# Every third expert row beside the top 16: a product on GpSimd and a sum on ScalarE in place of a dot on VectorE

### Which function is being tuned?

```python
def peer_block(t, w_q, key1, key2, down, up):      # t: tokens x 1024, the normed x2
    q = (t @ w_q).astype(jnp.float32).reshape(T, PEER_HEADS, 2, PEER_HALF)
    s1 = jnp.einsum('thd,nd->thn', q[:, :, 0], key1.astype(jnp.float32))
    s2 = jnp.einsum('thd,nd->thn', q[:, :, 1], key2.astype(jnp.float32))
    v1, i1 = lax.top_k(s1, PEER_TOPK)
    v2, i2 = lax.top_k(s2, PEER_TOPK)
    cand_s = (v1[..., :, None] + v2[..., None, :]).reshape(T, PEER_HEADS, PEER_TOPK * PEER_TOPK)
    cand_i = (i1[..., :, None] * N_KEYS + i2[..., None, :]).reshape(T, PEER_HEADS, PEER_TOPK * PEER_TOPK)
    best_s, pos = lax.top_k(cand_s, PEER_TOPK)
    expert = jnp.take_along_axis(cand_i, pos, axis=-1)
    gate = jax.nn.softmax(best_s, axis=-1)
    u = jnp.take(down, expert, axis=0)
    act = jax.nn.gelu(jnp.einsum('thed,td->the', u, t), approximate=False)
    vv = jnp.take(up, expert, axis=0)
    return jnp.einsum('the,thed->td', gate * act, vv)
```

### What does the change do?

In the slots that stand at marks 49 to 67, every third (nine for a prompt tile, eight for the first tile, nine also where the last tile runs alone) is no longer dotted by VectorE. GpSimd multiplies that row in place with the normed x2, after it has issued the gather seven slots later; ScalarE sums the product into `coef` and goes on as before.

```diff
+POOL_BACK = 7
+
+def shared_slots(t):
+    upto = slots_upto(t)
+    by_pool = list(range(upto[48] + 1, upto[67], 3))
+    return by_pool, [s for s in range(SLOTS) if s not in by_pool]
+
+SHARED = (shared_slots(0), shared_slots(1))
+by_pool, by_vector = ((lambda t, n=n: SHARED[min(t, 1)][n]) for n in range(2))
...
-        dotted = flag("dotted", SLOTS)
+        dotted = flag("dotted", len(by_vector(1)), len(by_vector(0)))
+        multiplied = flag("multiplied", len(by_pool(1)), len(by_pool(0)))
+        summed = flag("summed", len(by_pool(1)), len(by_pool(0)))
...
                     pool.indirect_dma_start(rows[:, g % RING, :], None, A["experts"],
                                             bass.IndirectOffsetOnAxis(expert[:, t % 2, s:s + 1], 0))\
                         .then_inc(row_in[g % RING].sem, 16)
+                    if s - POOL_BACK in by_pool(t):
+                        g = t * SLOTS + s - POOL_BACK
+                        r = g % RING
+                        pool.wait_ge(row_in[r].sem, 16 * (g // RING + 1))
+                        pool.tensor_tensor(down[:, r, :], down[:, r, :], tn_of(t), ALU.mult).then_inc(multiplied.sem, 1)
...
                     for s in slots:
-                        act.wait_ge(dotted.sem, dotted.due(t, s + 1))
+                        if s in by_pool(t):
+                            n, r = by_pool(t).index(s), (t * SLOTS + s) % RING
+                            act.wait_ge(multiplied.sem, multiplied.due(t, n + 1))
+                            act.activation(down[:, r, :], down[:, r, :], ACT.Copy, accum_out=coef[:, s:s + 1])\
+                               .then_inc(summed.sem, 1)
+                            act.wait_ge(summed.sem, summed.due(t, n + 1))
+                        else:
+                            act.wait_ge(dotted.sem, dotted.due(t, by_vector(t).index(s) + 1))
                         act.activation(coef[:, s:s + 1], coef[:, s:s + 1], ACT.Gelu).then_inc(gelued.sem, 1)
...
                 def dots(slots):
                     for s in slots:
+                        if s in by_pool(t):
+                            continue
```

### Where does the old version spend its time?

How to read it: one execution, slowest core, us unless ns; L and a number is a source line. 1 busy time by engine, 2 the same in 40 slices (tenths; PEclk the granted TensorE clock), 3 DMA queues, 4 the chain that set the end, 5 groups by cost and what they waited for, 6 DMA issues and landing times.

```text
span 3978.5 us, 43460 instructions
## 1 busy us (share of the span) xinstructions
PE 3053.6 (77%) x13880; PEld 1740.0 (44%) x13880; DVE 2887.4 (73%) x6010; ACT 1419.0 (36%) x4020; POOL 1533.8 (39%) x1323
## 2 busy tenths in 40 slices
PE   7999977778777877687778677867777778776556
PEld 4655645445453535263526353635353535352112
DVE  2221468688869886988698769976897788778775
ACT  2111133424433353335243524352435242523223
POOL 1333134333334433444244324432443244334554
PEclk9999989888898889898989898979987988888779
DMA  7234379998999999999989998999899989999998
GB/s 263 99 126 159 107 315 404 408 375 359 400 410 378 375 395 416 371 368 411 417 336 401 409 416 334 404 405 413 342 404 404 398 356 386 408 370 391 420 420 354
DMA packets 243305, 1424.83 MB, mean 358 GB/s; under 512 B 27763, under 2 KB 53107, under 8 KB 95606
## 3 DMA queue, kind: packets, MB, share of 16 engines
q0 software_dynamic: 170784, 1223.91, 76.1%
q1 hardware_dynamic: 61222, 180.44, 11.9%
q10 hardware_dynamic: 11072, 17.70, 1.3%
HBM read 1389.02 MB, written 34.17 MB: 358 GB/s over the span
## 4 chain that ended last, share of the span: by engine, by line
DVE 31%; PE 28%; DMA 13%; ACT 7%; issue 6%; POOL 1%; DVEq 0%; POOLq 0%; PEldq 0%; ACTq 0%
DVE ex_rows L1604 14%; PE mx_ps L1590 11%; DMA ex_rows<-experts,mx_expert 8%; PE mx_ps L1254 5%; DMA mx_xs<-w_q 3%; DVE mx_acc L1614 3%; DMA mx_ex<-w_out 2%; PE mx_ps L1032 2%; PE mx_ps L1039 1%; PE mx_ps L1237 1%; PE mx_ps L1035 1%; PE mx_ps L996 1%; POOL ex_rows L1549 1%; ACT ex_diag L1570 1%; DVE mx_pqb L1355 1%
## 5 line engine op out<-in xcount | busy, mean ns | idle before, releaser
L1549 POOL DMA_INDIRECT ex_rows<-experts,mx_expert x1152 | 1404.7, 1219 | 2064.3 <-PE mx_ps L1590 1241.7
L1590 PE MATMUL mx_ps<-ex_rows,ex_diag 128*128 128x512 f32 x2740 | 1481.1, 686 | 407.1 <-ACT ex_diag L1570 394.9
L1604 DVE CUSTOM_DVE_ANT_0 ex_rows<-ex_rows,mx_acc 128x1024 f32<-128x1024 f32 x1152 | 1374.2, 1222 | 209.6 <-DMA ex_rows<-experts,mx_expert 191.3
L1590 PEld LDWEIGHTS mx_ps<-ex_rows,ex_diag 128*128 128x128 f32 x2740 | 556.6, 216 | 1169.0 <-issue 1161.8
L1560 ACT ACTIVATE ex_coef<-ex_coef 128x1 f32<-128x1 f32 x1152 | 220.2, 201 | 1499.0 <-DVE ex_coef L1604 1496.5
L1614 DVE SCALAR_TENSOR_TENSOR mx_acc<-ex_rows,ex_coef,mx_acc 128x1024 f32<-128x1024 f32 x467 | 599.2, 1283 | 63.3 <-ACT ex_coef L1563 53.2
L1413 PE MATMUL mx_ps<-pj_w,pj_hT 128*128 128x432 f32 x768 | 294.0, 541 | 5.8 <-ACT mx_acc L1426 4.7
L1563 ACT ACTIVATE ex_coef<-ex_coef,mx_gate 128x1 f32<-128x1 f32 x1152 | 283.9, 284 | 10.6
L1570 ACT ACTIVATE ex_diag<-cn_ident,ex_coef 128x128 f32<-128x128 f32 x685 | 255.5, 393 | 10.7
L1413 PEld LDWEIGHTS mx_ps<-pj_w,pj_hT 128*128 128x128 f32 x768 | 147.3, 195 | 139.1 <-issue 136.4
L1560 ACT ACT_TABLE_LOAD x137 | 175.8, 1283 | 13.2 <-DVE ex_coef L1604 10.2
(11 more groups left out here) (316 smaller groups left out, 3847.6 us busy)
## 6 DMA issues: line engine op xcount, KB each, us to landing
mx_fac<-w_q SPq DMA_DIRECT2D x54, 512.0 KB, 11.9
mx_ex<-w_out SPq DMA_DIRECT2D x36, 512.0 KB, 10.3
mx_ex<-w_q SPq DMA_DIRECT2D x36, 512.0 KB, 12.0
ex_rows<-experts,mx_expert POOLq DMA_INDIRECT x1152, 11.1
mx_p_cur<-w_q SPq DMA_DIRECT2D x27, 512.0 KB, 14.0
mx_xs<-w_q SPq DMA_DIRECT2D x27, 512.0 KB, 15.5
proj_rows<-mx_acc ACTq DMA_DIRECT2D x48, 216.0 KB, 1.9
mx_fac<-w_out SPq DMA_DIRECT2D x18, 512.0 KB, 18.3
```

Of the source, the lines that this page charges most:

```text
L1549: pool.indirect_dma_start(rows[:, g % RING, :], None, A["experts"], bass.IndirectOffsetOnAxis(expert[:, t % 2, s:s + 1], 0))\
L1590: last = pe.matmul(bank(6 + c), diag[:, diags.due(t, n) % DIAGS, :], up[:, r, c * 512:(c + 1) * 512], start=n == 0, stop=n == len(on_pe(t) ...
L1604: dve.tensor_tensor_reduce(out=down[:, r, :], in0=down[:, r, :], in1=tn[:, :], scale=1.0, scalar=0.0, op0=ALU.mult, op1=ALU.add, accum_out ...
```

### How fast was the old version?

| | before |
|---|---|
| median of 3 runs | 4018.62 us (4008.57 to 4030.76) |
| profiled execution, its own time | 3980.27 us, span 3978.5 us |
| VectorE (DVE) busy | 2887.4 us, 73% |
| TensorE (PE) busy | 3053.6 us, 77% |
| ScalarE (ACT) busy | 1419.0 us, 36% |
| GpSimd (POOL) busy | 1533.8 us, 39% |
| DMA | 1424.83 MB, mean 358 GB/s |
| chain that ended last | DVE 31%, PE 28%, DMA 13%, ACT 7% |

### What was expected?

VectorE was taken to bound the routing stretch; of 11.7 us a tile in dots, at most 9 us could be kept and 6 us was counted, over eight tiles some 48 us: 3970 us, range 3920 to 4025 us.

### What happened to the run time?

New time over old: 1.0068, so slower.

The changed kernel takes 4045.75 us (median of 6 runs, 4035.86 to 4052.42) against 4021.03 us before (6 runs, 4008.57 to 4030.76): a ratio of 1.0068, 95% interval 1.0045 to 1.0091. It is slower by 25 us.

A forecast was written before the change was run, and what follows sets the result against it.

The forecast's parts named there:

- The step that failed: Top 16 and expert numbers: nine dots a prompt tile leave VectorE, about 11.7 us of 75; GpSimd multiplies instead, 21 us.
- late gathers: GpSimd's order: late gathers and late ring-row release cost some 5 us a tile more than the dots, 4060 us; slower 0.15.
- a multiply in GpSimd's order: GpSimd in the routing stretch: each multiply delays the next gather, so 6 us a tile is counted, from at most 9.
- GpSimd's idle time was enough: Routing stretch: nine multiplies, 21 us, fit into the 51.3 us in which GpSimd waits for PE to free ring rows.
- The cap by the transfers: Routing stretch: its bytes, 369 x 75, need 66 us at 419 GB/s, so at most 9 us a tile is gained.
- A dot was priced at 1.22 us: VectorE in the routing stretch: each dot costs 1.22 us plus 0.08 us to read the sum, nine about 11.7 us.
- The 983 ns: GpSimd's multiply of 128x1024: from 983 ns for 432 elements a partition, estimated at 2.3 us or a little more.
- GpSimd's wait of 51.3 us: Routing stretch: GpSimd waits 51.3 us for PE to free ring rows, room for 21 us of multiplies.
- VectorE did bound the stretch: Top 16 and expert numbers of one prompt tile: VectorE is the bound, busy 72.55 us of 75.
- ScalarE's sum: ScalarE in the routing stretch: about 1.2 us a sum, nine times 11 us, for which it has room.

### Why was the prediction wrong?

The prediction was 3970 us, a gain of 48 us, with 4025 us as the upper end; the time rose by 25 us to 4045.75 us.

- **The main cause: a product on GpSimd stops VectorE.** The step that failed took the dots' 11.7 us a tile off VectorE and charged the product to GpSimd alone; what the product costs VectorE was put at nothing. The product reads its rows from SBUF, and a VectorE operation with two SBUF inputs that meets it waits until it is over: a two-input operation of 0.82 us took 2.96 us beside a product, and the longest dot 3.9 us instead of 1.3 us.
- **What the products cost.** Zero fills of nearly the same length in place of the products, which write the same rows and read nothing, undo this. VectorE's busy time was 2892.9 us with the products and 2800.5 us with the fills (both with three idle matmuls put into a gap of TensorE ahead of the recurrent state's products, a change that was also made to the kernel before): 92 us for 80 products, 1.16 us each. That is all that the dots had cost: with them taken off and nothing put on GpSimd, VectorE's busy time fell from 2888.1 to 2795.5 us, 1.16 us a dot. Without the idle matmuls the products cost 82 us of it (2883.7 against 2801.2 us). The top 16 and the numbers took 75.9 us a tile, 74.4 us before; with the zero fills 65.8 us. In time the reads cost 61 us: 4015.1 us with the products, 3954.2 us with the fills, and 3985.8 us for the kernel before, each with those idle matmuls (59 us by the ratios to the kernel before, since the kernel with the fills ran on another chip). So with the idle matmuls the reads turn the sign. Without the idle matmuls the fills took 4009.4 us, 36 us less than the products, which can't be told from the 4021 us of the kernel before; the recurrent state's stage was longer in that profile, at a low granted clock, and why is open.
- **This could have been read beforehand.** The Trainium skill, "SBUF — State Buffer", section "Who interferes with whom", states that a VectorE instruction with two SBUF inputs contends with a GpSimd instruction that reads SBUF, not with one that only writes it, and that the contention is an exclusive lock. Both halves agree with the traces here: 3.9 us for the longest dot beside products, 1.3 us beside fills. The dot of a row with the normed x2 has two SBUF inputs, as have the comparisons and products that find the experts' numbers.
- **The late gathers were named, and sized at half.** The prediction took some 3 us a tile off for a multiply in GpSimd's order (9 us down to 6 us), and named late gathers as the strongest way to the other side. With the zero fills taken out altogether the kernel, with the idle matmuls, went from 3954.2 to 3905.1 us, 49 us or 6.1 us a tile. GpSimd's idle time was enough, as forecast, but the work came late for those behind it: a row is multiplied only after the gather seven slots later, ScalarE works in order and waits for it, VectorE waits for a coefficient behind that row (7.6 us in one tile), and the rows' transfers run at 366 instead of 403 GB/s in the top 16. These figures hold for the fills. With the products VectorE comes to that coefficient later and mostly finds it ready: over the whole kernel it waits 88.5 us for such coefficients with the fills, 51.6 us with the products and 57.0 us with nothing on GpSimd. With the fills, which hold GpSimd for as long, the kernel is no slower than the one before; so late gathers alone did not turn the sign. The three waits, in that order:

```profile
DVE mx_acc L1651 <- ACT ex_coef L1598: 88.5, 21, 11.2
```

```profile
DVE mx_acc L1646 <- ACT ex_coef L1593: 51.6, 22, 7.3
```

```profile
DVE mx_acc L1641 <- ACT ex_coef L1588: 57.0, 25, 7.4
```

- **The cap by the transfers was no bound.** At most 9 us a tile was allowed, from the bytes of one stretch at 419 GB/s. With nothing on GpSimd the saving was 76 us by the ratios and 81 us by the medians, 9.5 to 10.1 us a tile, and the stretch of one tile shrank to 65.4 us at 403 GB/s: some 26.4 MB instead of 27.7 MB were moved in it, and what is not moved in the stretch is moved later. The difference is small, and it is not why the forecast missed.
- **Terms that were a little off.** A dot was priced at 1.22 us and its read at 0.08 us, but the read runs beside the next operation, so nine dots are worth some 10.4 us a tile and not 11.7 us. The 983 ns from which the product was estimated is a mean over operations of 432 and of 96 elements a partition; those of 432 alone take 1133 ns, which would have given 2.7 us for a product that took 2.41 us. GpSimd's wait of 51.3 us counts one that had begun ahead of the stretch; it was idle for 44.1 us of the 75. None of these changes the outcome.
- **What held.** VectorE did bound the stretch: taking the dots off and adding no reads shortened it by 8.6 us. The product took 2.41 us (2.3 or a little more was estimated) and ScalarE's sum 1.05 us with 0.19 us for its read (1.2).

### What carries over to other kernels?

Before an elementwise operation with SBUF inputs goes to GpSimd, look at what VectorE does meanwhile: if that has two SBUF inputs, the time moves back to VectorE. Idle time on the engine that issues the gathers is not free either, as the 49 us above show; whether the work would cost less in another place of its order was not tried. And when two profiles of one kernel differ by 1%, compare stages before naming a cause: here the clearest difference of the two first profiles, 8 us a tile in the recurrent state's stage, was TensorE's clock, and the kernel before showed it too in a second profile.

### What did the runs show of the hardware?

- Beside a product of GpSimd a two-input operation on VectorE is held until the product ends: 2.96 us in place of 0.82 us. The one-input searches and sums are not: in the changed kernel 123 FIND_INDEX8, 55 MAX8, 73 MATCH_REPLACE8 and 8 TENSOR_REDUCE overlap a product, and on average each kind keeps its time within 3 ns.
- One one-input operation is held all the same, a cast of 128x128 from float32 to uint32 that takes 0.23 us: beside a product it took 1.23 to 2.23 us in four tiles, and beside zero fills, which read nothing, 0.79 to 0.89 us in three.
- A dot with its sum read out holds VectorE for 1.15 us, though the rows say 1.22 and 0.08 us: the next operation starts with the read, and the dot's end overlaps it.
- TensorE's granted clock falls in the recurrent state's stage of the kernel before too; TensorE has no work for 3.8 us ahead of it. In the same kernel one execution kept 1.00 through a tile's stage and took 29.3 us for it, another had 0.86 and took 35.6 us, and over the eight tiles the means are 30.4 and 37.9 us. Three matmuls of no use in that gap made the kernel before faster by 0.8% (ratio 0.9918, 0.9889 to 0.9946).
